# Order of the attention units and an output-projection tile summed in four parts, in a two-layer decoder step

## What was changed

The samples stand at units 1, 4, 6, 8, 11, 13, 15 and 18 and no longer at 1, 4, 7, ..., 22; units 19 to 23 are prompt heads. ScalarE's split of the first w_o panel moves from step 24 to step 21 and VectorE's from step 24 to step 22. TensorE sums the first tile of the output projection in four parts (chunks 0 to 3, 4 and 5, 6 to 10, 11 to 15), at the head of steps 24 to 27; the other fifteen tiles follow as before.

```diff
+    SAMPLE_AT = (1, 4, 6, 8, 11, 13, 15, 18)
+    HEAD_AT = tuple(p for p in range(UNITS) if p not in SAMPLE_AT)
+
     def unit(p):
-
-        b, k = divmod(p, 3)
-        return NH + b if k == 1 else 2 * b + k // 2
+        return NH + SAMPLE_AT.index(p) if p in SAMPLE_AT else HEAD_AT.index(p)
 
     def place(u):
-
-        return 3 * (u - NH) + 1 if u >= NH else 3 * (u // 2) + 2 * (u % 2)
+        return SAMPLE_AT[u - NH] if u >= NH else HEAD_AT[u]
...
@@ ScalarE, at the end of step s
-            if s == UNITS:
+            if s == UNITS - 3:
                 act.wait_ge(s_read, place(NH // 2 - 1) + 1)
                 hi_split(P_WO, 0)
...
@@ VectorE, at the end of step s
-            if s == UNITS:
-                dve.wait_ge(s_made, UNITS)
+            if s == UNITS - 2:
+                dve.wait_ge(s_made, place(NH + DB - 1) + 1)
                 lo_split(P_WO, 0)
...
@@ TensorE
+        def wo_part(lo, hi):
+
+            slot = P_WO % 2
+            for k in range(lo, hi):
+                if k == 0:
+                    pe.wait_ge(lo_made, P_WO + 1)
+                    pe.wait_ge(bank_read[slot], (P_WO + TOFF) // 2)
+                    pe.wait_ge(s_read, UNITS - 1)
+                pe.wait_ge(o_read, max(place(k), place(NH + DB - 1)) + 1)
+                wh, wl = w_hi[:, slot, k * P:(k + 1) * P], w_lo[:, slot, k * P:(k + 1) * P]
+                M(ps[:, slot, 0:NT], wh, x_hi[:, k, :], start=(k == 0), stop=False)
+                M(ps[:, slot, 0:NT], wh, x_lo[:, k, :], start=False, stop=False)
+                last = M(ps[:, slot, 0:NT], wl, x_hi[:, k, :], start=False, stop=(k == KT - 1))
+            if hi == KT:
+                last.then_inc(tile_made, 1)
+
         for s in range(UNITS + 4):
+            if s >= UNITS:
+                wo_part(*((0, 4), (4, 6), (6, 11), (11, KT))[s - UNITS])
             if s < UNITS:
                 scores(s)
...
-        pe.wait_ge(o_read, UNITS)
-        with pe.Fori(0, KT // 2) as i:
+        tile(P_WO + 1, 0, KT, x_hi, x_lo)
+        with pe.Fori(1, KT // 2) as i:
             for j in range(2):
                 tile(P_WO + j, i, KT, x_hi, x_lo)
```

## The computation

```python
def _nsa_layer(h, ckv, qpos, n_slc, sel_fn, win_fn, w_q_l, w_o_l, norms_l, rel_bias, w_in, w_out):
    hn = _rmsnorm(h, norms_l[0])
    proj = hn @ w_q_l
    q, gates = ...                       # 16 heads of 128, and sigmoid gates for 3 branches
    p_c = _attn_probs(q, ckv[:, :, 0], qpos, kpos_c, rel_bias, ...)
    o_c = ...                            # compressed blocks
    o_s = sel_fn(q, _select_blocks(p_c, qpos, n_slc))
    o_w = win_fn(q)                      # sliding window
    o = gates[:, :, 0] * o_c + gates[:, :, 1] * o_s + gates[:, :, 2] * o_w
    out = o.reshape(B, S, N_HEADS * HEAD_DIM) @ w_o_l          # 2048 x 2048
    h = h + _rmsnorm(out, norms_l[1])
    return _ffn_sublayer(h, norms_l, w_in, w_out)
```

## Where the time went without the edit

| | |
|---|---|
| time, median of three runs | 2552.59 us |
| the profiled execution's own time | 2553.11 us |
| its span in the trace | 2551.5 us |
| TensorE (PE) busy | 2502.1 us, 98% |
| VectorE (DVE) busy | 1196.6 us, 47% |
| ScalarE (ACT) busy | 923.5 us, 36% |
| GpSimd (POOL) busy | 268.0 us, 11% |
| chain of work that ended last | PE 89%, DVE 5%, ACT 3%, issue 1%, DMA 1%, POOL 1% |
| attention's units, first scores to first matmul of the output projection | 1367.1 to 1478.5 us of the span |

### Profiler output for the unedited kernel

How to read it: one execution, slowest core, us unless ns; L and a number is a source line. 1 busy time by engine, 2 the same in 40 slices (tenths; PEclk the granted TensorE clock), 3 DMA queues, 4 the chain that set the end, 5 groups by cost and what they waited for, 6 DMA issues and landing times.

```text
span 2551.5 us, 44249 instructions
## 1 busy us (share of the span) xinstructions
PE 2502.1 (98%) x17450; PEld 2465.0 (97%) x17450; DVE 1196.6 (47%) x1363; ACT 923.5 (36%) x1155; POOL 268.0 (11%) x316
## 2 busy tenths in 40 slices
PE   7999999999999999999999999999999999999997
PEld 7899999999999999999997799999999999999997
DVE  7564444444444444643535733744444444444444
ACT  5554233323332333532325633633233233323332
POOL 0420000000000001300002311400000000000012
PEclk9999999999999999999999999999999999999998
DMA  6444444344444444446445464344444444444443
GB/s 248 166 136 151 153 166 150 134 163 164 148 154 158 148 148 153 144 154 179 162 168 191 167 188 161 116 148 155 158 148 148 153 160 148 151 159 157 150 147 129
DMA packets 89738, 400.66 MB, mean 157 GB/s; under 512 B 13788, under 2 KB 24940, under 8 KB 60114
## 3 DMA queue, kind: packets, MB, share of 16 engines
q1 hardware_dynamic: 78066, 377.82, 43.6%
q0 software_dynamic: 6160, 12.60, 1.6%
q10 hardware_dynamic: 5456, 9.52, 1.0%
HBM read 392.16 MB, written 19.02 MB: 161 GB/s over the span
## 4 chain that ended last, share of the span: by engine, by line
PE 89%; DVE 5%; ACT 3%; issue 1%; DMA 1%; POOL 1%; SPq 0%; ACTq 0%; DVEq 0%
PE ps L1449 28%; PE ps L1451 28%; PE ps L1450 28%; PE ps L1549 2%; ACT w_hi L519 1%; DVE w_lo L854 1%; ACT y L626 0%; ACT x_hi L544 0%; PE ps L1575 0%; DMA rowsK<-cmp_data_dram 0%; POOL sc L1414 0%; ACT sq L552 0%; DVE ps L896 0%; DVE x_lo L872 0%; PE ps L1762 0%
## 5 line engine op out<-in xcount | busy, mean ns | idle before, releaser
L1449 PE MATMUL ps<-x_hi,w_hi 128*128 128x320 f32 x3536 | 1094.9, 310 | 5.9 <-DVE sg L1075 2.5
L1450 PE MATMUL ps<-x_lo,w_hi 128*128 128x320 f32 x3536 | 1093.3, 309 | 0.0
L1451 PE MATMUL ps<-x_hi,w_lo 128*128 128x320 f32 x3536 | 1093.2, 309 | 0.0
L854 DVE TENSOR_TENSOR w_lo<-w_raw,w_hi 128x2048 fp32r<-128x2048 f32 (+1 forms) x362 | 744.4, 2056 | 648.5 <-ACT w_hi L519 648.5
L519 ACT CAST w_hi<-w_raw 128x2048 fp32r<-128x2048 f32 (+1 forms) x362 | 619.0, 1710 | 508.9 <-PE ps L1451 478.4
L1449 PEld LDWEIGHTS ps<-x_hi,w_hi 128*128 128x128 f32 x3536 | 664.2, 188 | 7.9 <-DVE sg L1075 3.0
L1450 PEld LDWEIGHTS ps<-x_lo,w_hi 128*128 128x128 f32 x3536 | 664.3, 188 | 0.2
L1451 PEld LDWEIGHTS ps<-x_hi,w_lo 128*128 128x128 f32 x3536 | 664.3, 188 | 0.0
L1451 PE MATMUL ps<-hid_hi,w_lo 128*128 128x320 f32 x1408 | 435.1, 309 | 0.0
L1449 PE MATMUL ps<-hid_hi,w_hi 128*128 128x320 f32 x1408 | 435.1, 309 | 0.0
L1450 PE MATMUL ps<-hid_lo,w_hi 128*128 128x320 f32 x1408 | 435.1, 309 | 0.0
(11 more groups left out here) (267 smaller groups left out, 1465.7 us busy)
## 6 DMA issues: line engine op xcount, KB each, us to landing
w_raw<-w_in_dram SPq DMA_DIRECT2D x176, 1024.0 KB, 4.9
w_raw<-w_out_dram SPq DMA_DIRECT2D x128, 704.0 KB, 4.1
w_raw<-w_kv_dram SPq DMA_DIRECT2D x24, 1024.0 KB, 6.6
w_raw<-w_q_dram SPq DMA_DIRECT2D x17, 1024.0 KB, 4.9
w_raw<-w_o_dram SPq DMA_DIRECT2D x15, 1024.0 KB, 5.3
win_out_dram<-win_kv_dram POOLq DMA_DIRECT2D x8, 992.0 KB, 5.4
rowsK<-cmp_data_dram SPq DMA_DIRECT2D x16, 256.0 KB, 9.1
pastK<-slc_k_dram SPq DMA_DIRECT2D x16, 256.0 KB, 3.5
```

The source lines that it names most:

```text
L854: V.tensor_tensor(w_lo[:, slot, 0:width], src, w_hi[:, slot, 0:width].bitcast(F32), ALU.subtract).then_inc(lo_made, 1)
L1449: M(out, wh, xh[:, k, :], start=(k == 0), stop=False)
L1450: M(out, wh, xl[:, k, :], start=False, stop=False)
L1451: last = M(out, wl, xh[:, k, :], start=False, stop=(k == kt - 1))
```

## Expected

TensorE was taken to set the pace, 14.84 us busy of 15. At most 4.6 us saved, less what the split, head run and late values take back, summed to -0.5 to +3 us, likeliest +1: 2553.5 us, range 2548.5 to 2558.

## Timing with the edit

Run time stayed within half a per cent, up by 0.29%.

The changed kernel takes 2559.88 us, the median of nine runs (2556.79 to 2562.77), against 2552.09 us before (nine runs, 2550.72 to 2556.05): a ratio of 1.0029, 95% interval 1.002 to 1.0037. It is slower, by 7.4 us by the ratio. Its profiled execution took 2559.88 us, with a span of 2558.3 us; TensorE's busy time is 2502.2 us, as before to 0.1 us. So TensorE has no more work; it waits more.

A forecast was written before the change was run, and what follows sets the result against it.

The forecast's parts named there:

- The idle time at the end, about 4.6 us, is the most that can be won.: End of the attention: TensorE idles about 4.6 us, offered to the first tile's 48 matmuls; saving at most 4.6 us.
- The first tile ends within 0.5 us of before, or 1 us later.: First output-projection tile: VectorE's split delays unit 23's scores some 2.2 us; tile ends within 0.5 us, or 1 us later.
- A run of heads costs some 1 us: Heads alone: scores, VectorE, GpSimd and transposes pace them at about 4.4 us, TensorE needs 4.15; some 1 us more.
- the values behind the second panel's load up to 2 us: Values load queued behind the second panel's 8.2 us transfer: it would be late by some 2 us.
- The values land late, because of the panel.: Samples two units apart: 9 us, not 13, to refill the values buffer; just in time, except behind the second panel.

## Afterwards

### Why the prediction was wrong

The forecast was 2553.5 us, within 2548.5 to 2558; the kernel took 2559.88 us, 7.4 us over the kernel before by the ratio.

The main cause is the order of the units: of the 7.4 us it makes 6.7. With the new order alone, and the splits and the first tile where they had been, the kernel took 2558.95 us against 2552.29 us. The profile shows 4.70 us of this in the stretch from the first transposes of probabilities to the second tile of the output projection. It has two parts. When all samples used the first sample's keys and values, so that nothing was loaded again, the order alone still took 4.3 us more than the kernel before (2555.91 against 2551.56 us), and the same stretch was 3.13 us longer than before. The rest is transfers that come late: 1.57 us in the profiles, some 2.3 us in the median times, which is not clear of the noise.

What the second half of the change wins, it loses again where the panel is split. With VectorE's split of the first panel cut from 2048 to 128 columns (the other low parts are left out) the changed kernel took 2555.95 us. From the transposes of unit 19 to the end of the second tile the order alone takes 37.78 us, the changed kernel with the small split 33.98 us, and with the whole split 37.65 us: 3.8 us won and 3.7 us lost.

Point by point:

- *The idle time at the end, about 4.6 us, is the most that can be won.* TensorE's waits in the stretch before do come to 4.6 us, though 0.8 us of them stand ahead of the end. With the small split the first tile ended 4.6 us sooner than with the order alone. That the two numbers are equal is in part luck, as the order alone waits longer at its end than the kernel before (5.1 and 3.7 us). Put at nothing was the second tile, which then waits 0.9 us for the split of its own panel.
- *The first tile ends within 0.5 us of before, or 1 us later.* It ended 4.0 us later, and with nothing loaded again still 1.9 us later. The forecast had VectorE's queue in order: the split comes ahead of the scores of unit 23 and pushes the probabilities of units 22 and 23 back by 2.2 us. That is the smaller part. When VectorE was kept busy for the same 2.27 us with a maximum, which reads one operand, TensorE waited 1.12 us at unit 22, and the end of the attention took 1.3 us more than with the small split. The larger part, 2.4 us, is on GpSimd: beside the split its multiplication for unit 21 takes 3.10 us, not 1.04, and TensorE waits 2.33 us for it; beside the maximum it took 1.04 us. The Trainium skill, page SBUF — State Buffer, section Who interferes with whom, says that a VectorE instruction with two inputs in SBUF contends with a GpSimd instruction that reads SBUF, that the port pair they share is an exclusive lock, and that `tensor_reduce` does not contend on trn2. The traces agree: the multiplication took 3.10 us beside the split, began 0.07 us behind the split's start and ended 0.90 us behind its end; beside the maximum it took 1.04 us.
- *The wait then costs twice.* This was not in the forecast. After the 2.33 us wait the granted clock was at half (0.50, 1.2 GHz) for 3.4 us, and the outputs of one unit took 2.9 us where 1.75 us is usual. The two other kernels with a wait of 2.34 us at this place show the same; in the kernels where it was 0.2 to 1.5 us the clock stayed full there.
- *A run of heads costs some 1 us, and the values behind the second panel's load up to 2 us.* This is the step that failed: the order was put at 3 us at most and cost 6.7 us of time, 4.70 us of it in the stretch. The run of heads alone was sized about right: its heads follow each other in 4.4 us as forecast, with 0.8 us of wait at unit 19, where 0.2 us was usual, and 0.8 us more at the end. Put at nothing was the other half of the order: where samples stand two apart, the transposes of the head between them wait for GpSimd. In the order alone, without loads, they waited 0.55, 0.45, 0.55 and 0.45 us at units 5, 7, 12 and 14, where three apart the wait is 0.19 us at most. TensorE has no slack there (the kernel before is busy 14.84 us of 15): its waits in the stretch grew by 3.4 us, and the stretch by 3.13 us.
- *The values land late, because of the panel.* Late transfers were right, but the transfer was another: it was the keys of unit 13 that came late, by 1.85 us, and the values by 0.17 us only. The panel was not the cause: loaded later, it left a wait of 1.60 us there. The median landing of the keys' last part before, 4.3 us, seemed to fit into two units, and ahead of units 6, 8 and 15 it did (3.9 to 4.5 us); ahead of unit 13 it was 6.4 us. Why there is open.

Not explained is the part of the time that the stretch does not show: 4.70 of 6.7 us with the order alone, 5.15 of 7.4 us with the whole change. Both stretches lie within the 95% intervals of the times (4.3 to 10.2 us and 5.1 to 9.4 us). One place shows in all seven profiles with the new order: at the start of the feed-forward part TensorE waits 2.7 us for VectorE's `sg`, where the kernel before waits 1.17 us, and the work behind the stretch takes 0.7 to 3.0 us longer in them. As there is one profile of the kernel before, whether the change brings this is open.

### What to carry to other kernels

Where an interleaving runs without a gap on its bottleneck engine, its spacing is part of the tuning: before units are pushed together, compare for every pair of neighbours the work the bottleneck engine has in between with the chain through the other engines, and every single-buffered load with the new distance, at its slowest landing and not at its median. Work that is moved into another engine's idle time also brings its preparation along: look at what runs on GpSimd in that moment if the preparation is a VectorE operation with two operands in on-chip memory, and at what the next piece of work then waits for. And time a reordering and what it is meant to allow separately: here the second could win 3.8 us, lost 3.7 of them to its own preparation, and both were hidden behind the first.

### What the runs showed of the hardware

- A multiplication of 128 by 512 on GpSimd took 3.10 us beside a VectorE subtraction of 2048 columns with two operands, 1.04 us beside a VectorE maximum over the same 2048 columns, and 1.11 us beside the same subtraction on 128 columns.
- The keys' last transfer (512 KB) landed in 5.6 to 7.7 us ahead of unit 13, and its issue took 0.97 to 1.52 us there; ahead of units 6, 8 and 15 it landed in 3.9 to 4.5 us, with an issue of 0.62 us. ScalarE's queue issued values 0.75 us after the issue at unit 13 had begun, but also 0.6 to 0.8 us after that at unit 6, so this alone does not make the keys late.
- After a TensorE wait of 2.33 or 2.34 us behind an evenly busy stretch, in three profiles, 3.4 us ran at a granted clock of 0.50, and so they did in another kernel behind the wait of 3.17 us for keys. Behind the changed kernel's wait of 1.85 us for keys the clock stayed full, and so it did in all eight profiles behind the 2.10 us ahead of the first transposes.
